# Two FFNs' down product as seven block products instead of eight, in an fp32 hybrid encoder layer

## The diff under test

The down product is written as seven block products over 2 x 2 blocks: token halves x feature halves x output halves. The features of a pair become tiles p and p + 11, so that the pair's four quarters are the four blocks of the gated product. A unit is now one of 7 products x 11 tiles (q, k) and does 12 matmuls into four PSUM banks; the banks alternate between products. Unit (q, k) takes one stored block of the gated product or of its sums (STORED), and one 128x512 block of the down weights (WD_BLOCKS), which for products 1 to 4 holds a sum.

- VectorE forms four sums of the gated product per pair (`pair_sum`): two right after the wide multiplication, two in the next gate matrix, after products 0 and 1; after the last pair, all four at once. A pair's stores grow from four blocks to seven, in three transfers.
- VectorE forms sums of weight blocks in place in `wd_raw` (`combine`), in products 0 to 3, for the next product.
- The first three products are copied out of PSUM by ScalarE (`keep`: u1, u5, u7), the others added by VectorE (`evict`); further additions into `rows` are spread over later units.
- The weights of a gate or up matrix are loaded by two transfers of 128 columns (512-byte rows) instead of one of 256.
- SP issues units 0 to 7 and weight tiles 0 to 3 within the last matrix, ahead of the last table chunk's outputs; units 8 to 11 go behind the remaining tiles and the last stores, and ahead of the residual; unit 10 waits until the stores have landed.
- The table chunks move by one slot.

```diff
-            yield from self.until("pe", self.CHUNK_AT + 7 * ch + 6)
+            yield from self.until("pe", self.CHUNK_AT + 7 * ch + 7)
...
-            yield from self.until("pe", self.CHUNK_AT + 7 * ch + 8)
+            yield from self.until("pe", self.CHUNK_AT + 7 * ch + 9)
...
-            yield from self.until("act", self.CHUNK_AT + 7 * ch + 7)
+            yield from self.until("act", self.CHUNK_AT + 7 * ch + 8)
...
-            yield from self.until("act", self.CHUNK_AT + 7 * ch + 9)
+            yield from self.until("act", self.CHUNK_AT + 7 * ch + 10)
...
-            yield from self.until("dve", self.CHUNK_AT + 7 * ch + 7)
+            yield from self.until("dve", self.CHUNK_AT + 7 * ch + 8)
...
+STORED = ((0, 0), (1, 1), (1, 3), (1, 2), (0, 1), (0, 2), (0, 3))
+WD_BLOCKS = ((0, 0), (0, 0), (0, 1), (0, 0), (0, 0), (1, 0), (1, 1))
+COMBINING = 4
...
-        wd = [[at("wd_hi0", [P, D], F32R, "S"), at("wd_lo0", [P, D], F32R, "S", 4 * KB)],
-              [at("wd_hi1", [P, D], F32R, "A_hi"), at("wd_lo1", [P, D], F32R, "A_lo")]]
+        wd = [[at(f"wd{u}{i}", [P, HALF], F32R, "S", 2 * KB * (2 * u + i)) for i in range(2)] for u in range(2)]
...
+        u1, u5, u7 = at("u1", [P, QUAD, HALF], F32, "B_hi", 48 * KB), at("u5", [P, QUAD, HALF], F32, "B_lo", 48 * KB), at("u7", [P, QUAD, HALF], F32, "A_hi")
...
-                sp.dma_start(raw[j][:], weights[j][:, :, 2 * p * P:2 * (p + 1) * P]).then_inc(s_raw[j], 16)
+                for t in range(2):
+                    at = (p + t * PAIRS) * P
+                    sp.dma_start(raw[j][:, :, t * P:(t + 1) * P], weights[j][:, :, at:at + P]).then_inc(s_raw[j], 16)
+            def store_pair(p):
+                sp.wait_ge(s_h, p + 1)
+                sp.dma_start(hidden[p, 0, 0:3].rearrange("q f s -> f q s"), h[:, 0:3]).then_inc(s_hout, 16)
+                sp.wait_ge(s_hs, 4 * p + 3)
+                sp.dma_start(hidden[p, 1, 1:4].rearrange("q f s -> f q s"), g[:, 1:4]).then_inc(s_gout, 16)
+                sp.wait_ge(s_hs, 4 * p + 4)
+                sp.dma_start(hidden[p, 0, 3], h[:, 3]).then_inc(s_hout, 16)
+
+            def load_unit(v):
+                q, k = v // PAIRS, v % PAIRS
+                sp.dma_start(h_raw[v % 8][:], hidden[(k,) + STORED[q]]).then_inc(s_hraw[v % 8], 16)
...
+                        store_pair(p - 1)
+                    if n == MATS - 1:
+                        sp.wait_ge(s_lo, PRODUCTS * MATS)
+                        sp.wait_ge(s_hout, 32 * (PAIRS - 1))
+                        sp.wait_ge(s_gout, 16 * (PAIRS - 1))
+                        for v in range(8):
+                            load_unit(v)
+                        sp.wait_ge(s_mm, PRODUCTS * (MATS - 1) + 1)
+                        for k in range(4):
+                            sp.dma_start(wd_raw[k][:], w_down[k * P:(k + 1) * P, :]).then_inc(s_wd[0], 16)
...
+            for k in range(4, FT):
                 if k % 4 == 0:
                     sp.wait_ge(s_mm, PRODUCTS * (MATS - 1) + k // 4 + 1)
                 sp.dma_start(wd_raw[k][:], w_down[k * P:(k + 1) * P, :]).then_inc(s_wd[k // 4], 16)
-            sp.wait_ge(s_h, PAIRS)
-            sp.dma_start(hidden[PAIRS - 1].rearrange("q f s -> f q s"), h).then_inc(s_hout, 16)
-            sp.wait_ge(s_hout, 16 * PAIRS)
-            sp.wait_ge(s_c12, MATS)
-            if tb:
-                tb.sync_end(sp)
+            store_pair(PAIRS - 1)
+            for v in range(8, 12):
+                sp.wait_ge(s_dlo, 2 * (v - 7))
+                if v == PAIRS - 1:
+                    sp.wait_ge(s_hout, 32 * PAIRS)
+                    sp.wait_ge(s_gout, 16 * PAIRS)
+                load_unit(v)
...
+            if tb:
+                tb.sync_end(sp)
+            for v in range(12, UNITS):
+                sp.wait_ge(s_dlo, 2 * (v - 7))
+                load_unit(v)
...
+                    elif q in (4, 5):
+                        unit_high(q - 4)
...
+                act.wait_ge(s_hraw[v % 8], 16 * (v // 8 + 1))
+                act.copy(hh[v % 2][0][:], h_raw[v % 8][:]).then_inc(s_dhi, 1)
+                if 1 <= q <= COMBINING:
+                    act.wait_ge(s_tt, (q - 1) * PAIRS + k + 1)
...
+                act.copy(wd[v % 2][0][:], wd_of(q, k)).then_inc(s_dhi, 1)
...
+            def keep(q, i):
+                tile_done(act, q, i)
+                dst, done = ((u1, s_u1), (u5, s_u5), (u7, s_u7))[q]
+                act.copy(dst[:, i, :], unit_bank(q, i)).then_inc(done, 1)
...
+            for v in range(2, UNITS):
+                q, k = v // PAIRS, v % PAIRS
+                unit_high(v)
+                if 1 <= q <= 3 and k < QUAD:
+                    keep(q - 1, k)
...
+                q, k = v // PAIRS, v % PAIRS
+                dve.wait_ge(s_dhi, 2 * v + 1)
+                dve.tensor_tensor(hh[v % 2][1][:], h_raw[v % 8][:], hh[v % 2][0][:].bitcast(F32), ALU.subtract).then_inc(s_dlo, 1)
+                dve.wait_ge(s_dhi, 2 * v + 2)
+                dve.tensor_tensor(wd[v % 2][1][:], wd_of(q, k), wd[v % 2][0][:].bitcast(F32), ALU.subtract).then_inc(s_dlo, 1)
...
+            def pair_sum(p, i):
+                if i == 1:
+                    dve.wait_ge(s_hs, 4 * p + 1)
+                if i == 3:
+                    dve.wait_ge(s_hs, 4 * p + 3)
+                out, a, b, op = ((g[:, 1], h[:, 3], h[:, 1], ALU.add), (g[:, 2], g[:, 1], h[:, 0], ALU.subtract),
+                                 (g[:, 3], h[:, 0], h[:, 3], ALU.subtract), (h[:, 3], h[:, 2], g[:, 2], ALU.subtract))[i]
+                dve.tensor_tensor(out, a, b, op).then_inc(s_hs, 1)
...
+                        if p:
+                            dve.wait_ge(s_hout, 32 * p)
...
+                        if p and not j:
+                            dve.wait_ge(s_gout, 16 * p)
...
+                    elif q in (4, 5):
+                        unit_low(q - 4)
+                    if p and not j and q < 2:
+                        pair_sum(p - 1, q + 2)
...
+                    dve.wait_ge(s_h, p + 1)
+                    for i in range(2 if p + 1 < PAIRS else 4):
+                        pair_sum(p, i)
...
+            def evict(q, i):
+                tile_done(dve, q, i)
+                bank_ = unit_bank(q, i)
+                if q == 3:
+                    dve.wait_ge(s_u1, i + 1)
+                    dve.tensor_tensor(u1[:, i, :], bank_, u1[:, i, :], ALU.add).then_inc(s_v, 1)
+                if q == 4:
+                    into(high_left(i), bank_, s_o21, 2, i)
+                if q == 5:
+                    into(low_left(i), bank_, s_o11, 1, i)
+                if q == 6:
+                    into(low_right(i), bank_, s_o12, 1, i)
...
+            def combine(q, k):
...
+                out, a, b = ((wd_block(0, 0, k), wd_block(0, 1, k), wd_block(0, 0, k)), (wd_block(0, 1, k), wd_block(1, 1, k), wd_block(0, 1, k)),
+                             (wd_block(0, 0, k), wd_block(1, 1, k), wd_block(0, 0, k)), (wd_block(0, 0, k), wd_block(1, 0, k), wd_block(0, 0, k)))[q]
+                dve.tensor_tensor(out, a, b, ALU.subtract).then_inc(s_tt, 1)
+            for v in range(UNITS):
+                q, k = v // PAIRS, v % PAIRS
+                if q >= 4 and k < QUAD:
+                    evict(q - 1, k)
+                if v:
+                    unit_low(v + 1)
+                if q < COMBINING:
+                    combine(q, k)
+                if q == 2 and 4 <= k < 8:
+                    add_u1(k - 4)
+                if q == 3 and 4 <= k < 8:
+                    add_u7_left(k - 4)
+                if q == 4 and 4 <= k < 8:
+                    spread(k - 4)
+                if q == 4 and 7 <= k:
+                    add_v(k - 7)
+                if q == 5 and 4 <= k < 8:
+                    add_w(k - 4)
+                if q == 5 and 7 <= k:
+                    add_u7(k - 7)
+                if q == 6 and 3 <= k < 7:
+                    add_w_low(k - 3)
```

More of the change, by code:

```diff
@@ L861, in high @@
                 else:
[L862 removed]
+                    act.wait_ge(s_raw[j], 32 * (n // 2 + 1))
                 act.copy(A_hi[:, q], src).then_inc(s_hi, 1)
@@ L1048, in final_row, with into @@
-            def final_row(m):
-                dve.scalar_tensor_tensor(out=rows[:, m, :], in0=rows[:, m, :], scalar=stat[:, 3, m:m + 1], in1=fgain[:],
+            def into(out, src, done, round_, i):
+                if round_:
+                    dve.wait_ge(done, (round_ - 1) * QUAD + i + 1)
+                dve.scalar_tensor_tensor(out=out, in0=src, scalar=0.5, in1=out, op0=ALU.mult, op1=ALU.add).then_inc(done, 1)
+            low_left, low_right = (lambda i: rows[:, i, left]), (lambda i: rows[:, i, right])
@@ new lines, in _ @@
+            high_left, high_right = (lambda i: rows[:, QUAD + i, left]), (lambda i: rows[:, QUAD + i, right])
+            def evict(q, i):
[10 more added lines that the diff above has]
+                    into(low_right(i), bank_, s_o12, 1, i)
@@ L1050, in final_row @@
+            def final_row(i):
+                m = FINAL[i]
```

(15 more changed lines are left out.)

199 lines of the change are left out of this document (96 added, 103 removed).

## What the kernel has to compute

```python
D_MODEL, SEQ, D_FF, FFN_RES = 1024, 1024, 2816, 0.5

def _swiglu(x, w_gate, w_up, w_down):
    return (jax.nn.silu(x @ w_gate) * (x @ w_up)) @ w_down

h = h + FFN_RES * _swiglu(_rmsnorm(h, ffn1_norm), ffn1_w_gate, ffn1_w_up, ffn1_w_down)
...
h = h + FFN_RES * _swiglu(_rmsnorm(h, ffn2_norm), ffn2_w_gate, ffn2_w_up, ffn2_w_down)
return _rmsnorm(h, final_norm)
```

## Baseline

| | us |
|---|---|
| median of 3 runs | 2445.79 (2445.03 to 2451.75) |
| the profiled execution, device time | 2445.71 |
| its span, first to last instruction | 2443.6 |
| TensorE busy | 2227.4 (91%) |
| VectorE busy | 1281.9 (52%) |
| ScalarE busy | 863.9 (35%) |
| GpSimd busy | 582.6 (24%) |
| mean granted clock of TensorE, share of full | 0.958 |

### One profiled run, no edit

How to read it: one execution, slowest core, us unless ns; L and a number is a source line. 1 busy time by engine, 2 the same in 40 slices (tenths; PEclk the granted TensorE clock), 3 DMA queues, 4 the chain that set the end, 5 groups by cost and what they waited for, 6 DMA issues and landing times. The chain is left out here.

```text
span 2443.6 us, 27322 instructions
## 1 busy us (share of the span) xinstructions
PE 2227.4 (91%) x10338; PEld 1846.6 (76%) x10338; DVE 1281.9 (52%) x1944; ACT 863.9 (35%) x1396; POOL 582.6 (24%) x500
## 2 busy tenths in 40 slices
...
GB/s 100 101 91 102 89 112 97 101 285 103 48 35 93 114 104 131 102 78 71 127 73 6 4 6 1 95 177 39 95 87 92 81 87 69 90 182 224 50 53 67
DMA packets 169729, 223.63 MB, mean 92 GB/s; under 512 B 32064, under 2 KB 121664, under 8 KB 169088
## 3 DMA queue, kind: packets, MB, share of 16 engines
q1 hardware_dynamic: 169600, 221.90, 28.1%
...
## 5 line engine op out<-in xcount | busy, mean ns | idle before, releaser
L48 PE MATMUL psum<-f_B_hi,f_A_hi 128*128 128x512 f32 x1232 | 483.5, 392 | 1.4 <-ACT rows L879 1.1
L50 PE MATMUL psum<-f_B_hi,f_A_lo 128*128 128x512 f32 x1232 | 479.8, 389 | 0.0
L49 PE MATMUL psum<-f_B_lo,f_A_hi 128*128 128x512 f32 x1232 | 479.5, 389 | 0.0
L48 PE MATMUL psum<-f_wd_hi,f_hh 128*128 128x512 f32 x704 | 274.8, 390 | 8.0 <-DVE f_hh L979 8.0
L49 PE MATMUL psum<-f_wd_lo,f_hh 128*128 128x512 f32 x704 | 274.4, 390 | 0.0
L50 PE MATMUL psum<-f_wd_hi,f_hh 128*128 128x512 f32 x704 | 274.4, 390 | 0.0
L48 PEld LDWEIGHTS psum<-f_B_hi,f_A_hi 128*128 128x128 f32 x1232 | 231.3, 188 | 50.0 <-issue 2.8
L50 PEld LDWEIGHTS psum<-f_B_hi,f_A_lo 128*128 128x128 f32 x1232 | 231.2, 188 | 48.7
L49 PEld LDWEIGHTS psum<-f_B_lo,f_A_hi 128*128 128x128 f32 x1232 | 231.4, 188 | 46.9
L977 DVE TENSOR_TENSOR f_wd_lo<-f_wd_raw,f_wd_hi 128x1024 fp32r<-128x1024 f32 x88 | 107.8, 1225 | 301.0 <-ACT f_wd_hi L898 301.0
L898 ACT CAST f_wd_hi<-f_wd_raw 128x1024 fp32r<-128x1024 f32 x88 | 92.8, 1055 | 352.2 <-PE psum L50 324.1
...
## 6 DMA issues: line engine op xcount, KB each, us to landing
f_raw<-ffn_w_gate SPq DMA_DIRECT2D x22, 1024.0 KB, 5.4
f_raw<-ffn_w_up SPq DMA_DIRECT2D x22, 1024.0 KB, 5.5
hidden<-rows SPq DMA_DIRECT2D x22, 1024.0 KB, 6.2
f_h_raw<-hidden SPq DMA_DIRECT2D x88, 256.0 KB, 2.7
f_wd_raw<-ffn_w_down SPq DMA_DIRECT2D x44, 512.0 KB, 14.3
rows<-x SPq DMA_DIRECT2D x16, 512.0 KB, 7.8
...
ga_raw<-w_in SPq DMA_DIRECT2D x16, 512.0 KB, 4.5
```

The lines of the kernel that those rows point to most:

```text
L48: pe.matmul(out, lhs_hi, rhs_hi, start=first, stop=False, skip_group_check=go_on)
L49: pe.matmul(out, lhs_hi, rhs_lo, start=False, stop=False, skip_group_check=go_on)
L50: return pe.matmul(out, lhs_lo, rhs_hi, start=False, stop=last, skip_group_check=go_on)
```

## On the chip

Run time went down by 0.76%.

The changed kernel takes **2429.41 us** (median of 4 runs, 2425.84 to 2431.01) where the kernel before took 2445.91: a ratio of 0.9924, 95% interval 0.9908 to 0.9941. The forecast was 2427. The profiled execution has a span of 2428.3 us, 15.3 under that of before.

What follows compares the result with a forecast made beforehand. TensorE's matmul pace was taken to bound the down products; -59.8 - 9.4 + 21 + 3 + 20 + 3.6 + 3 = -18.6 us against 2445.7 gave 2427 us, range 2390 to 2446.

Steps and rivals of the forecast that it cites:

- Removed matmuls: Down products of both FFNs: 264 fewer matmuls at 0.2267 us each, -59.8 us.
- feeders that keep up: Down-product units: ScalarE and VectorE deliver in 2.29 of 2.72 us, hidden under TensorE's matmuls, price 0.
- The old gap: First FFN: TensorE's 8.04 us idle before the first down weights, and the slow clock after it, go: -9.4 us.
- Late loads, 21: Down products: loads of units 8 and 12 come late through SP's queue, together +21 us, between 0 and 30.
- the forecast's 6.1: Second FFN's down product: unit 8's load 6.1 us late; unit 12 adds 6.0 more.
- Rival A: Down products: unit 8 is not late, its load overtaking the weights; 2407 us, chance 0.20.
- The clock, 3: Down products: two of the load waits may cost the slower clock's 1.4 us again, +3 us.
- Table chunks, 20: First FFN's gate and up: eight 2.4 us stalls for VectorE's copies, 19, plus 1 for matrix 4's setup chains: +20 us.
- rival B: First FFN's table chunks: GpSimd's sums miss VectorE's, chunks cost 2 us in all; 2409 us, chance 0.15.
- The start, 3.6: Start of both FFNs: 512-byte rows make the second gate or up matrix 1.8 us later each, +3.6 us.
- The end, 3: After the last matmul: a final row ahead of four evictions, and four squares, +3 us, 0 to 5.

Runs made afterwards that it cites:

- Experiments 7: Changed kernel plus one more 128x512 VectorE operation per down-product unit from the fourth on: down products 225.2 and 225.7 us.
- 8: Changed kernel plus two more 128x512 VectorE operations per down-product unit from the fourth on: down products 247.6 and 252.1 us.
- Experiments 3: Changed kernel, SyncE issuing units 8, 9 and the last pair's stores ahead of weight tiles 16 to 21: 2421.37 us, 0.9901.
- 4: Changed kernel, SyncE issuing the residual rows behind unit 17 instead of ahead of unit 12: 2413.78 us, 0.9867.
- 11: Changed kernel, units 8, 9 and last stores issued ahead of weight tiles 16 to 21, and residual rows behind unit 17: 2404.56 us, 0.9829.
- experiments 2: Changed kernel, GpSimd's third and fourth weight sums in odd matrices held until VectorE's first two gated-product sums are done: 2425.21 us, 0.9918.
- 9: Changed kernel, GpSimd's third and fourth weight sums in odd matrices held until all four of VectorE's gated-product sums are done: 2431.13 us, 0.9942.
- 12: Changed kernel, units 8, 9, stores earlier, residual later, GpSimd's third and fourth sums in first FFN's odd matrices held past VectorE's table copies: 2393.18 us, 0.9787.
- experiment 6: Changed kernel, each gate or up matrix loaded by one transfer of 1 KB rows instead of two of 512-byte rows: gate and up 471.9 and 418.9 us.

## Looking back

### Why the prediction was right, and where it was not

- **Removed matmuls, and feeders that keep up.** Right: 924 per FFN, TensorE full from unit 13 on. Experiments 7 and 8 put the limit between four and five VectorE operations per unit; the kernel has three in most.
- **The old gap.** Right; it is gone.
- **Late loads, 21.** Right in place and cause. The waits of both down products sum to 9.5 + 10.2 = 19.7. In f2 5.2 at units 2 and 8 stand for the forecast's 6.1, and 5.06 at unit 12 for 6.0. Experiments 3, 4 and 11 show the cause. Rival A falls: loads landed 10.6 and 12.2 us after issue, behind what stood ahead of them.
- **The clock, 3.** Too small. The step "Two of these waits may cost the clock's 1.4 us again" failed: all four waits of over 3 us were followed by the lower clock, and so was f1's 1.79 at unit 2, and these five stretches cost 1.7 to 3.0 us each. What the two down products took beyond 2 x 209.5 us and the 19.7 of waits is 224.4 + 224.7 - 419.0 - 19.7 = 10.4. These 7 us more, less 1.3 of smaller waits, are within a microsecond the 5.3 by which the two down stages fell short of the forecast.
- **Table chunks, 20.** Right in the sum, 20.4, but not in its parts: 1.8 per wait (14.3) where 2.4 was taken; 3.5 more in other waits, mostly around matrix 4's setup chains, where 1 was taken; and some 2.5 of slower matmuls that had no term, 1.7 of it in one stretch at half pace behind the wait at 453.05. The mechanism, two GpSimd sums in VectorE's way, is shown by experiments 2, 9 and 12; that the waits vanish only when GpSimd is held past the copies also answers rival B.
- **The start, 3.6.** Wrong. The step "the new megabyte lies between 5.5 and 9.0. I take 7.3" took the price of one 512 KB transfer twice; the two overlap almost entirely. f2's gate and up grew by 0.3 (experiment 6). The 0.3 us of the earlier trace rows, read there as a wait for the second matrix, is none: it stands in the fifth matrix (n = 4), and before the change TensorE did not wait for the second one at all.
```profile
144.88 0.47 PE L48 MATMUL psum<-f_B_hi,f_A_hi 128*128 128x512 f32 x1 [0.30 <-DVE rows L1009]
```
- **The end, 3.** Right: 2.6.

The profiled execution became 15.3 us shorter where 18.6 was summed: 7 of clock too little, 3 of start and 1 of waits too much, and 1 in the middle, which the change doesn't touch. The parts that missed nearly cancelled, so the mechanisms carry the forecast, but that it came within 3 us is partly luck.
